# Hybrid trunk layer: side work of the xs stage re-placed, the decay matrix made ahead of it, and weight buffers in attention's operands

**Profile.** The page is one execution under the profiler, slowest core; times in us unless marked ns, Lnnn a source line. Parts: engine busy times, 40 slices in busy tenths (PEclk is TensorE's granted clock), DMA queues, the critical chain, the costliest instruction groups (busy, mean ns, idle before and its releaser), DMA issues.

```text
span 811.5 us, 9547 instructions; the slowest of 8 cores (807.0 to 811.5 us)
## 1 busy us (share of the span) xinstructions
PE 741.4 (91%) x3321; PEld 476.9 (59%) x3321; DVE 637.0 (78%) x770; ACT 520.2 (64%) x629; POOL 0.2 (0%) x4
## 2 busy tenths in 40 slices
PE   4999999889999999999988999999999997977688
PEld 3677667577667777776545555555555554533344
DVE  5867466977776655547988999999999999987776
ACT  6735545633365553646789777778777777866664
POOL 0000000000000000000000000000000000000000
PEclk9999999989999999999999999999999999999999
DMA  8976444444544347999999999999999999999995
GB/s 266 317 174 190 151 147 125 136 139 144 168 149 169 110 156 269 327 331 331 331 338 326 314 334 325 337 330 332 336 328 340 328 339 318 341 334 334 322 322 190
DMA packets 60138, 215.04 MB, mean 265 GB/s; under 512 B 6974, under 2 KB 7102, under 8 KB 60024
## 3 DMA queue, kind: packets, MB, share of 16 engines
q1 hardware_dynamic: 58112, 210.92, 78.3%
q10 hardware_dynamic: 1978, 3.51, 2.0%
HBM read 213.14 MB, written 1.13 MB: 264 GB/s over the span
## 4 chain that ended last, share of the span: by engine, by line
PE 62%; DMA 14%; DVE 14%; issue 6%; ACT 4%; SPq 0%; DVEq 0%; ACTq 0%
PE ps L472 16%; PE ps L474 15%; PE ps L473 15%; DVE wlo L1106 8%; PE ps L506 5%; DMA raw<-w_all 5%; DMA late<-w_all 5%; PE ps L508 4%; DMA work<-w_all 2%; DMA work<-xT 2%; ACT whi L810 2%; PE ps L574 2%; PE ps L682 1%; PE ps L653 1%; PE ps L768 1%
## 5 line engine op out<-in xcount | busy, mean ns | idle before, releaser
L1106 DVE TENSOR_TENSOR wlo<-raw,whi 128x1024 fp32r<-128x1024 f32 x174 | 210.7, 1222 | 91.1 <-ACT whi L810 90.2
L810 ACT ACTIVATE whi<-raw 128x1024 fp32r<-128x1024 f32 x174 | 182.5, 1055 | 137.1 <-PE ps L474 125.1
L1106 DVE TENSOR_TENSOR wlo<-late,whi 128x1024 fp32r<-128x1024 f32 x150 | 179.5, 1221 | 21.7 <-ACT whi L810 20.7
L810 ACT ACTIVATE whi<-late 128x1024 fp32r<-128x1024 f32 x150 | 156.6, 1055 | 39.5 <-PE ps L474 23.9
L1106 DVE TENSOR_TENSOR wlo<-work,whi 128x1024 fp32r<-128x1024 f32 x69 | 83.6, 1221 | 22.7 <-ACT whi L810 22.4
L472 PE MATMUL ps<-whi,hhi 128*128 128x512 f32 (+3 forms) x256 | 101.1, 395 | 0.0
L474 PE MATMUL ps<-whi,hlo 128*128 128x512 f32 (+3 forms) x256 | 99.3, 388 | 0.0
L473 PE MATMUL ps<-wlo,hhi 128*128 128x512 f32 (+3 forms) x256 | 99.1, 387 | 0.0
L810 ACT ACTIVATE whi<-work 128x1024 fp32r<-128x1024 f32 x69 | 72.5, 1055 | 29.1 <-PE ps L474 21.5
L472 PE MATMUL ps<-whi,work_r 128*66 128x512 f32 x176 | 70.8, 402 | 16.2 <-DVE wlo L1106 15.5
L472 PE MATMUL ps<-hhi,whi 128*128 128x512 f32 x176 | 72.7, 413 | 12.6 <-DVE wlo L1106 11.8
(11 more groups left out here) (225 smaller groups left out, 909.6 us busy)
## 6 DMA issues: line engine op xcount, KB each, us to landing
raw<-w_all SPq DMA_DIRECT2D x174, 512.0 KB, 9.2
late<-w_all SPq DMA_DIRECT2D x150, 512.0 KB, 14.9
work<-w_all SPq DMA_DIRECT2D x69, 512.0 KB, 15.0
work<-xT SPq DMA_DIRECT2D x8, 512.0 KB, 13.2
work<-bias_rows ACTq DMA_DIRECT2D x16, 66.0 KB
bias_rows<-work ACTq DMA_DIRECT2D x1, 595.0 KB
work<-x_own ACTq DMA_DIRECT2D x1, 528.0 KB
late<-w_all SPq DMA_DIRECT2D x2, 256.0 KB, 18.0
```

The costliest lines, as they stand in the source:

```text
L810: A(whi[:, n % NW, :], raw_slot(n), ACT.Copy).then_inc(hi_ready, 1)
L1106: V.tensor_tensor(wlo[:, n % NW, :], raw_slot(n), whi[:, n % NW, :].bitcast(F32), ALU.subtract).then_inc(lo_ready, 1)
```

**Old kernel.**

| what | value |
|---|---|
| three timed runs | 813.47, 814.25, 854.28 us; median 814.25 |
| the profiled execution | 813.31 us; its slowest core spans 811.5 us (cores 807.0 to 811.5) |
| granted TensorE clock of the cores | 0.992 to 0.998 of full speed |
| busy, share of the span | TensorE 91%, VectorE 78%, ScalarE 64% |
| moved | 215.04 MB, mean 265 GB/s |
| chain that ended last | TensorE 62%, DMA 14%, VectorE 14%, issue 6%, ScalarE 4% |

**Computes.**

```python
h = rmsnorm(x, norm_mix)                                  # x: 1 x 512 x 2048, float32
z, xbc, dt, q, k, v, q_idx, k_idx, w_idx, sc_b, sc_c, sc_h = split(h @ w_in)
# SSD: xbc = silu(conv4(xbc)); xs, B, C = split(xbc); dt = softplus(dt + bias); a = cumsum(dt * -exp(a_log))
#   lmat[l,s] = exp(a[l] - a[s]) for s <= l        (the decay matrix, 16 heads)
#   y = ((C B^T) * lmat) (xs dt) + exp(a) C state + D xs;  y = rmsnorm(y * silu(z))
# DSA: top-128 keys by the indexer, 8 heads x 64 with QK RMSNorm, bias, softmax, times v
# short conv: sc_b * conv3(sc_c * sc_h)
x = x + concat([y_ssd, y_att, y_sc]) @ w_out
h2 = rmsnorm(x, norm_ffn)
x = x + (silu(conv3(h2 @ ffn_w_gate)) * (h2 @ ffn_w_up)) @ ffn_w_down      # d_ff 5632
```

**Patch.** The fresh buffers: the two of `seg` and the one of `diag` go; five are added in attention's kT, btile and logit regions and in score, first used by units 78 to 85 and let go by the ends of heads' steps; `state` takes a place at unit 100. Those in btile and logit are used until unit 95 only, `state` until 117. `state` and the last h buffer share the semaphores of the two that were let go. The decay matrix (`seg_l`, its matmuls, `gmat`) moves from steps 69 to 74 to steps 24 to 27, in memory of its own that a later tile (yhi, ylo) reuses. The steps of the eight xs tiles move by nought to six units; top-k, the key norm, C B^T and the product g move too; `schs`, `act` and `down_sb` lie in `rstd`.

```diff
-FRESH += [(86, ("conv", 0)), (87, ("conv", 1)), (88, ("conv", 2)), (90, ("seg", 0)), (91, ("seg", 1))]
-FRESH += [(93, ("h", 0)), (94, ("h", 8)), (96, ("h", 1)), (97, ("h", 9)), (99, ("diag", 0)), (102, ("h", 2)), (103, ("h", 10)), (105, ("z", 0))]
-FRESH += [(108, ("h", 3)), (109, ("h", 11)), (113, ("h", 4)), (114, ("h", 12)), (118, ("h", 5)), (119, ("h", 13))]
-FRESH += [(123, ("h", 6)), (124, ("h", 14)), (128, ("h", 7)), (129, ("h", 15))]
+FRESH += [(78, ("kt", 0)), (79, ("kt", 1)), (81, ("bias", 0)), (82, ("score", 0)), (85, ("logit", 0))]
+FRESH += [(93, ("conv", 0)), (94, ("conv", 1)), (95, ("conv", 2)), (96, ("h", 0)), (97, ("h", 8)), (98, ("h", 1)), (99, ("h", 9))]
+FRESH += [(100, ("state", 0)), (104, ("h", 2)), (105, ("h", 10)), (106, ("z", 0)), (109, ("h", 3)), (110, ("h", 11)), (114, ("h", 4)), (115, ("h", 12))]
+FRESH += [(119, ("h", 5)), (120, ("h", 13)), (124, ("h", 6)), (125, ("h", 14)), (129, ("h", 7)), (130, ("h", 15))]
-UNTIL = {("diag", 0): FIRST["up", 0], ("z", 0): FIRST["gate", 1], ("h", 13): FIRST["down", 0],
+UNTIL = {("bias", 0): 95, ("logit", 0): 95, ("state", 0): 117, ("score", 0): FIRST["up", 0], ("z", 0): FIRST["gate", 1], ("h", 13): FIRST["down", 0],
+SIGNAL = {("state", 0): ("bias", 0), ("h", 7): ("logit", 0)}
...
-XPAD = [35, 41, 46, 52, 58, 63, 67, 71]
-XSILU = [37, 42, 48, 54, 60, 64, 68, 74]
-XTR = [37, 42, 48, 54, 60, 64, 68, 74]
-XDD = [38, 43, 49, 55, 61, 65, 69, 75]
-XSTATE = [39, 44, 50, 56, 62, 66, 70, 76]
+XPAD = [38, 43, 49, 55, 61, 65, 69, 73]
+XSILU = [41, 46, 53, 58, 63, 67, 71, 75]
+XTR = [42, 48, 54, 60, 64, 68, 72, 76]
+XDD = [43, 49, 55, 61, 65, 69, 73, 77]
+XSTATE = [44, 50, 56, 62, 66, 70, 74, 77]
-TOP = {25: 1, 27: 1, 28: 2, 29: 2, 34: 2, 37: 2, 40: 2, 42: 2, 45: 1, 48: 1}
+TOP = {25: 1, 27: 1, 28: 2, 29: 2, 31: 1, 34: 2, 37: 2, 40: 1, 42: 2, 45: 1, 48: 1}
-SEG = [(0, 7, 4), (7, 14, 5), (14, 16, 4)]
+SEG = [(0, 7, 4), (7, 14, 5), (14, 16, 6)]
...
+            seg_t, gmat_t = (r.enter_context(nc.sbuf_tensor(name, [P, KT, OWN], F32)) for name in ("seg_t", "gmat_t"))
-        nsq = wk(R3, 512)
+        nsq = wk(R3 + 1552, 1024).rearrange("p (s t) -> p s t", s=2)
-        schs = wk(R2 + 1056, 512, SCW).rearrange("p (t n) -> p t n", t=4)
+        schs = rstd[0:SCW, :].rearrange("p (t n) -> p t n", t=4)
...  # SyncE, in load(n)
-                if place == "seg" and i == 0:
+                if place == "kt" and i == 0:
+                    sy.wait_ge(att_s, HEADS)
+                if place == "bias":
+                    sy.wait_ge(att_log, HEADS)
+                if place == "score":
+                    sy.wait_ge(att_max, HEADS)
+                if place == "logit":
+                    sy.wait_ge(att_t, HEADS)
+                if place == "state":
                     sy.wait_ge(yoff_ready, 1)
...  # TensorE, in side(n)
+                if n == 26:
+                    pe.wait_ge(segl_ready, 1)
+                    pe.wait_ge(idx_relu, HEADS)
+                    for h0, h1, b in SEG:
+                        for h in range(h0, h1):
+                            ins = M(bank(b, OWN, c0=(h - h0) * OWN, n=OWN), seg_l[:, h, :], C("triu", OWN), start=True, stop=True)
+                    ins.then_inc(seg_ready, 1)
-                if n == 70:
+                if n == 57:      # C B^T, with its waits
-                if n == 77:
+                if n == 79:      # y_off
...  # ScalarE, in side(n)
+                if n == 30:      # squares of k, into two buffers; were at 31, one buffer
-                for p in (2 * (n - 37) // 3, 2 * (n - 37) // 3 + 1) if n in (37, 40) else ():
+                for p in (n - 36, n - 35) if n in (36, 38) else ():
-                if n == 74:      # the 2nd and 3rd exponent; the 1st was at 71
+                if n == 27:      # all three
...  # VectorE, in side(n)
-                if n == 69:
+                if n == 24:      # seg_l
-                if n == 72:
+                if n == 59:      # cbm
-                if n == 76:
+                if n == 70:      # gmat times cbm
```

More of the change, by code:

```diff
@@ L132 @@
 FRESH = [(n, ("raw", n)) for n in range(NRAW)]
-FRESH += [(86, ("conv", 0)), (87, ("conv", 1)), (88, ("conv", 2)), (90, ("seg", 0)), (91, ("seg", 1))]
-FRESH += [(93, ("h", 0)), (94, ("h", 8)), (96, ("h", 1)), (97, ("h", 9)), (99, ("diag", 0)), (102, ("h", 2)), (103, ("h", 10)), (105, ("z", 0))]
-FRESH += [(108, ("h", 3)), (109, ("h", 11)), (113, ("h", 4)), (114, ("h", 12)), (118, ("h", 5)), (119, ("h", 13))]
-FRESH += [(123, ("h", 6)), (124, ("h", 14)), (128, ("h", 7)), (129, ("h", 15))]
+FRESH += [(78, ("kt", 0)), (79, ("kt", 1)), (81, ("bias", 0)), (82, ("score", 0)), (85, ("logit", 0))]
+FRESH += [(93, ("conv", 0)), (94, ("conv", 1)), (95, ("conv", 2)), (96, ("h", 0)), (97, ("h", 8)), (98, ("h", 1)), (99, ("h", 9))]
+FRESH += [(100, ("state", 0)), (104, ("h", 2)), (105, ("h", 10)), (106, ("z", 0)), (109, ("h", 3)), (110, ("h", 11)), (114, ("h", 4)), (115, ("h", 12))]
+FRESH += [(119, ("h", 5)), (120, ("h", 13)), (124, ("h", 6)), (125, ("h", 14)), (129, ("h", 7)), (130, ("h", 15))]
 NSLOT = len(FRESH)
 HOME = dict(FRESH)
-UNTIL = {("diag", 0): FIRST["up", 0], ("z", 0): FIRST["gate", 1], ("h", 13): FIRST["down", 0],
+UNTIL = {("bias", 0): 95, ("logit", 0): 95, ("state", 0): 117, ("score", 0): FIRST["up", 0], ("z", 0): FIRST["gate", 1], ("h", 13): FIRST["down", 0],
          **{("h", 8 + i): FIRST["gate", 2 * i + 1] for i in range(5)}}
-SLOT, TURN, BEFORE = [], [], []
+SIGNAL = {("state", 0): ("bias", 0), ("h", 7): ("logit", 0)}
+SLOT, TURN, BEFORE, LOADED = [], [], [], []
 _held = []
-_fresh = [n for n, _ in FRESH]
 _until = [UNTIL.get(place, NU) for _, place in FRESH]
+_signals = [place for _, place in FRESH if place not in SIGNAL]
+_last = {}
 for _n in range(NU):
     if _n in HOME:
-        BEFORE.append(-1)
-        SLOT.append(_fresh.index(_n))
-        TURN.append(1)
+        _slot = [n for n, _ in FRESH].index(_n)
     else:
@@ L154 @@
             _held.pop(0)
-        BEFORE.append(_held.pop(0))
-        SLOT.append(SLOT[BEFORE[_n]])
-        TURN.append(TURN[BEFORE[_n]] + 1)
+        _slot = SLOT[_held.pop(0)]
+    _place = FRESH[_slot][1]
+    _signal = _signals.index(SIGNAL.get(_place, _place))
+    SLOT.append(_slot)
+    LOADED.append(_signal)
+    _before, _turn = _last.get(_signal, (-1, 0))
+    BEFORE.append(_before)
+    TURN.append(_turn + 1)
+    _last[_signal] = (_n, _turn + 1)
     _held.append(_n)
+NSIGNAL = len(_signals)
 PC_NAMES = [("gmix", 16), ("gffn", 16), ("cw", 48), ("cb", 12), ("scw", 12), ("fcw", 132), ("dskip", 16),
@@ L208, in hybrid_block @@
         misc = sb("misc", [P, T])
+        with ExitStack() as r:
+            seg_t, gmat_t = (r.enter_context(nc.sbuf_tensor(name, [P, KT, OWN], F32)) for name in ("seg_t", "gmat_t"))
         yhi = sb("yhi", [P, KT, OWN], F32R)
@@ L272, in hybrid_block @@
         zs = [wk(R2 + at, 512, OWN).rearrange("p (t n) -> p t n", t=4) for at in (4360, 4872)]
-        gmat, seg_l = (wk(R2 + at, 16 * OWN, OWN).rearrange("p (h t) -> p h t", t=OWN) for at in (0, 1568))
-        schs = wk(R2 + 1056, 512, SCW).rearrange("p (t n) -> p t n", t=4)
+        seg_l, gmat = seg_t[0:OWN, :, :], gmat_t[0:OWN, :, :]
+        schs = rstd[0:SCW, :].rearrange("p (t n) -> p t n", t=4)
         cbm = small[0:OWN, 1008:1008 + 2 * OWN].rearrange("p (g t) -> p g t", g=2)
@@ L287, in hybrid_block @@
         gtok, res = (wk(R2, 2 * COLS).rearrange("p (s n) -> p s n", s=2) for _ in range(2))
-        act = wk(R2 + 1056, 8 * OUT).rearrange("p (s j t) -> p s j t", s=2, j=4)
-        down_sb = wk(R2 + 1056, COLS)
+        act = rstd.rearrange("p (s j t) -> p s j t", s=2, j=4)
+        down_sb = rstd[:, :]
         utok = wk(R2 + 4360, 2 * COLS).rearrange("p (s n) -> p s n", s=2)
@@ L335, in hybrid_block @@
         xo_loaded = sem("xo_loaded")
-        raw_loaded = [sem(f"raw_loaded{i}") for i in range(NSLOT)]
+        raw_loaded = [sem(f"raw_loaded{i}") for i in range(NSIGNAL)]
         hi_ready, lo_ready, w_used = sem("hi_ready"), sem("lo_ready"), sem("w_used")
@@ L358, in hybrid_block @@
             sem(s) for s in ("cb_ready", "cbm_ready", "yoff_ready", "segl_ready", "seg_ready", "seg_exp"))
-        g_ready, yoff_done, skip_added, ydiag_ready = sem("g_ready"), sem("yoff_done"), sem("skip_added"), sem("ydiag_ready")
+        g_ready, yoff_done, ydiag_ready = sem("g_ready"), sem("yoff_done"), sem("ydiag_ready")
         gate_done, gn_sq, gn_r0, gn_done, ssd_tr, ssd_scaled = (
@@ L411, in raw_slot @@
                 return late[:, 2 * i:2 * i + 2, :].rearrange("p r c -> p (r c)")
-            return wk({"conv": i * U, "seg": R2 + 1568 + i * U, "diag": R2, "z": R2 + 4360}[place], U)
+            return wk({"conv": i * U, "kt": R2 + 1288 + i * U, "score": R2, "bias": R3, "logit": R3 + U, "state": R2 + 3336, "z": R2 + 4360}[place], U)
         def store(sy, n):
@@ L432, in load @@
                     sy.wait_ge(w_used, PASSED[i % 8] + 1)
-                if place == "diag":
```

(69 more changed lines are left out.)

**Effect.** Faster: a run takes 1.2% less time than it did.

| | before | after |
|---|---|---|
| timed runs | 813.47, 814.12, 814.25, 854.28 us | 802.54, 805.26, 805.69, 820.99 us |
| median | 814.18 us | 805.48 us |
| spans of the cores in the profiled execution | 807.0 to 811.5 us | 796.8 to 800.7 us |

The ratio is 0.9884, 95% interval 0.9849 to 0.9919: the change makes the kernel 1.2% faster. (The 854.28 and 820.99 us runs are disturbed ones and are left out of the ratio.)

What follows compares the result with a forecast made beforehand. Engines set the pace up to about 305 us, saturated DMA from 325 us, so the last weights' landing sets the end. 814.25 - 3.5 (buffers) - 2.5 (side work) = about 808 us; predicted 808.0, range 801.5 to 814.

Steps and rivals of the forecast that it cites:

- The end is set by when the last weights land: Saturated half, from 325 us on: DMA moves 332 GB/s without pause; each 512 KB unit fetched earlier can save 1.58 us.
- Three to four of the buffers' 7.9 us of lead pass the stretch at 450 us: Around 450 to 470 us: of the lead from five units fetched early, 3 to 4 us survive buffers being freed late.
- The side work returns 2.5 us net: At 130 to 200 us: moving steps apart returns perhaps half of TensorE's 7.5 idle us, less a new wait; 2.5 net.
- The key norm is part of this: At 130 to 200 us: TensorE waits 1.5 us for the key norm, partly recoverable by moving steps apart.
- The read of the last xs product at step 73 is a new wait of 1 to 1.5 us: At step 73, just ahead of v's second chunk, which needs that bank: a new wait of 1 to 1.5 us.
- The two terms add: Whole kernel: 3.5 us from buffers and 2.5 us from side work, both subtracted from 814.25, giving about 808 us.
- Slower by eight waits of a microsecond on the xs banks: Eight xs tiles: later bank reads hold TensorE about a microsecond each, DMA lead lost at 450 us; about 818 us, no separate chance.

**Why the prediction was right, and which of its terms were off.**

The prediction was 808.0 us, range 801.5 to 814; measured 805.48 us against 814.18. The direction and the range held. The sum, 3.5 us from the buffers plus 2.5 us from the side work, was short by 2.5 us, and both terms were mis-sized, in opposite directions: alone, the buffers gave nothing (ratio 0.9994) and the side work 5.3 us (0.9935). So that the total came out as near as it did is partly luck. In what follows a unit is one 512 KB load of weights, it is split when VectorE's operation on it has ended, and times of units are medians of 8 cores.

**Main cause.** The steps of the eight xs tiles, which moved by one to six units, no longer make TensorE wait for VectorE's xdd products (xs scaled by its weights, which the state matmuls read). With these steps alone put back the kernel took 815.9 us beside 818.6 before, a ratio of 0.9968 instead of the 0.9884 that the full change has on another chip: they carry 6.9 us of the 9.5 (1.16% of 818.6). On the same chip the nearest kernel, the full change with only the key norm put back, has 0.9888, which makes it 6.5 us. With the xs steps back, TensorE's three waits for the xdd products are back too, 5.6 us against 5.7 before the change, and on the slowest core so is the low clock. This is what the steps are worth with the new buffers in place; without these, all of the side work together gave 5.3 us. What such a wait looks like before the change, on TensorE of core 5, the weight matmuls of lines 472 to 474 left out:
```profile
158.36 0.77 PE L574 MATMUL ps<-cm,work 128*128 128x128 f32 x5 [1.24 <-ACT work L934]
...
164.82 2.07 PE L682 MATMUL ps<-work 128*128 128x128 f32 x8 [2.95 <-DVE work L1219]
```
and what VectorE did meanwhile:
```profile
159.73 0.68 DVE L1205 MAX8 small<-work 66x8 f32<-66x512 f32 x1
160.45 0.09 DVE L1206 MATCH_VALUE_LOAD work<-small,work 66x8 f32 x1
160.53 0.67 DVE L1206 MATCH_REPLACE8 work<-small,work 66x512 f32<-66x512 f32 x1
161.23 0.69 DVE L1205 MAX8 small<-work 66x8 f32<-66x512 f32 x1
161.96 0.09 DVE L1206 MATCH_VALUE_LOAD work<-small,work 66x8 f32 x1
162.04 0.67 DVE L1206 MATCH_REPLACE8 work<-small,work 66x512 f32<-66x512 f32 x1
162.74 1.23 DVE L1106 TENSOR_TENSOR wlo<-raw,whi 128x1024 fp32r<-128x1024 f32 x1
163.88 0.28 DVE L1217 TENSOR_TENSOR work<-ps,small 66x128 f32<-66x128 f32 x1
164.08 0.68 DVE L1219 TENSOR_TENSOR work<-ps,small 128x512 f32<-128x512 f32 x1
```
The transposes were done near 159.1 us, and the state matmuls stand two steps later. Two rounds of top-k (3 us) and a split came first on VectorE, so xdd was ready at 164.8 us. After the change, core 5:
```profile
172.15 0.71 PE L592 MATMUL ps<-cm,work 128*128 128x128 f32 x5
...
175.75 1.16 PE L707 MATMUL ps<-work 128*128 128x128 f32 x8
```
```profile
172.97 0.67 DVE L1210 MATCH_REPLACE8 work<-small,work 66x512 f32<-66x512 f32 x1
173.67 1.23 DVE L1115 TENSOR_TENSOR wlo<-raw,whi 128x1024 fp32r<-128x1024 f32 x1
174.82 0.28 DVE L1227 TENSOR_TENSOR work<-ps,small 66x128 f32<-66x128 f32 x1
175.02 0.68 DVE L1229 TENSOR_TENSOR work<-ps,small 128x512 f32<-128x512 f32 x1
```
Two rounds of top-k still stand ahead of the first xdd, but they end 0.8 us after the transposes instead of 3.6, xdd is ready at 175.7 us, and TensorE does not wait.

Point by point:
- *The end is set by when the last weights land.* The rows agree: after the change the DMA share at 700 to 760 us is again 1.00 and TensorE is busy 46.3 of 60 us.
- *Three to four of the buffers' 7.9 us of lead pass the stretch at 450 us.* This step failed. The full change brought the landing of unit 98 forward by 15.3 us, 7.5 of it more than the engines had gained; unit 178 landed 7.9 us earlier than before and was split 7.8 us earlier: none of the extra lead passed. The DMA share at 400 to 450 us fell from 0.98 to 0.92. The new buffers alone gave 0.9994 (0.9976 to 1.0013) of the time before.
- *The side work returns 2.5 us net.* The step was half the idle time of the stretch, less the new wait, and the half was far too small: unit 78 was split 8.6 us earlier, and the units from 98 to 258 7.8 us. All of the 8.4 us that TensorE had waited between 140 and 262 us came back, not half, and on the slowest core the clock with them (0.95 to 1.00 at 130 to 200 us).
- *The key norm is part of this.* Hardly: with it alone put back the ratio was 0.9888 (0.9858 to 0.9918) against 0.9884, and TensorE waited 1.1 us more.
- *The read of the last xs product at step 73 is a new wait of 1 to 1.5 us.* Right: 1.2 us, once.
- *The two terms add.* By the medians they don't, and no term for it stood in the sum. Side work alone gave 0.9935, buffers alone 0.9994; together they would make 0.993, and the full change is at 0.988. The traces suggest why. There are two limits on when a middle unit lands: one full load after another from the time the DMA engines fill up, and buffers that the engines let go. Before the change both were tight at once (share 0.96 to 1.01 between 325 and 500 us, with loads issued at 450 to 470 us landing 7.3 us later). Buffers alone relaxed the first and ran into the second, with pauses (0.93 from 360 to 450 us). Side work alone relaxed the second and ran into the first: the DMA engines filled up at 305 us and had no pause left to close, and unit 178, though split 8.1 us earlier than in the trace before, landed only 2.9 us earlier. With both, 3.9 us came on top: 0.9888 with the buffers and without the key norm's part, 0.9935 with all of the side work and without the buffers, on one chip. The intervals of these two overlap by a hair (0.9858 to 0.9918, 0.9914 to 0.9956), so the size is not sure.
- *Slower by eight waits of a microsecond on the xs banks.* Did not happen: between 100 and 330 us each core has the one wait of 1.2 us.

Open: how much of these 3.9 us only makes up for what the re-placed steps themselves delay (the last state product moved from step 76 to 77 and y_off from 77 to 79, and loads wait for both), and what the early decay matrix is worth by itself. The traces give a hint for the latter: with the xs steps put back, units 62 to 78 are split within 60.3 us, where the kernel before and the one with only the buffers changed take 62.2 and 62.3; the decay matrix and C B^T had left this stretch, so they may be worth some 2 us of the engines' time.

**What to carry to other kernels.**

When a saturated transfer phase follows a compute-paced one, write down both limits on it, when it fills up and how fast buffers come free, and see which is tight where the queue is shortest. If both are, a change to one alone shows less than its part in the pair (here nothing and 5.3 us, against 9.5 together), and it takes the pair to judge either. A lead in loads beyond what the engines themselves have gained is lost in a stretch where the consumer frees buffers more slowly than the transfers fill them (here all 7.5 us of it); compare landing times unit by unit rather than the share of a stretch. And idle time of a paced engine ahead of such a phase can count in full, with the clock that it costs, when the rows name removable waits for it and the loads can keep up: here it did with the new buffers, and gave 5.3 us without them. Halving it for caution was the larger error here: 2.5 us counted, and the engines 7.8 us ahead.

**What the hardware showed that was not expected.**

TensorE's clock fell on some cores only, after the same waits. In the kernel before, TensorE of every core waits 1.2 us near 157 us and some 2.95 us near 163 us; at 160 to 180 us the granted clock is then 0.83 on cores 0 and 5, 0.91 on core 7 and 1.00 on the other five. Core 5, where the clock rises again near 170.9 us:
```profile
168.40 0.63 PE L473 MATMUL ps<-hlo,whi 128*128 128x512 f32 x1
168.82 0.63 PE L474 MATMUL ps<-hhi,wlo 128*128 128x512 f32 x1
...
170.53 0.56 PE L472 MATMUL ps<-hhi,whi 128*128 128x512 f32 x1
170.92 0.40 PE L473 MATMUL ps<-hlo,whi 128*128 128x512 f32 x1
```
The same core after the change, at a granted clock of 1.00:
```profile
178.85 0.39 PE L490 MATMUL ps<-hhi,whi 128*128 128x512 f32 x1
179.09 0.39 PE L491 MATMUL ps<-hlo,whi 128*128 128x512 f32 x1
179.32 0.39 PE L492 MATMUL ps<-hhi,wlo 128*128 128x512 f32 x1
```
Matmuls start 0.43 us apart at the lower level (1.2 GHz) and 0.23 us apart at the upper one (2.4 GHz). The Trainium skill, TensorE: Matmul & The Clock Gate, section "Wait — 56ns, not 53.3ns?", gives 426.7 and 215.7 ns for 512 columns; the trace agrees at the lower level and is some 8% above at the upper one. From the split of unit 40 to that of unit 53, cores 1 to 4 and 6 take 44.5 us, core 7 46.0, and cores 0 and 5 47.2: the fallen clock cost these two about 2.8 us. The kernel's time is that of its slowest core, and cores 0 and 5 are the longest of the eight (809.4 and 811.5 us, the others 807.0 to 808.9), so in this execution a clock drop on two of eight cores was paid. After the change all eight cores are at 1.00 in this stretch and take 43.2 or 43.3 us from unit 40 to unit 53, and their longest span is 800.7 us.

Chips differ in what a saturated load costs: 1.580 us a unit on one, 1.599 to 1.603 us on the other, between the same units, and 814.2 against 818.6 us for the same kernel.
